# One step later for the pool maps of the sample-side first mixer stage of an eight-core decoder kernel

## The chip, the cores and the metric

The program runs on all 8 NeuronCores of one Trainium2 chip, each core on one eighth of the batch (one prompt sequence of 2048 positions and 16 of the 128 sample sequences of 8 positions). Nothing is exchanged between cores. The metric is device time in microseconds of the slowest core. Three runs of the kernel before gave 1500.83, 1502.24 and 1647.15 us, median 1502.24.

## The reference

Two trunk layers. The change lies in the first mixer, layer 0:

```
h = rmsnorm(x, norm_mix[l]) * (1 + sc1) + sh1
proj = h @ w_in0[e]                       # columns: a (pool), xin, bg, cg
ya, npool = pool_mixer(a, ...)            # per group g of 128 channels: mean over w = 2, 4, 8, 16 rows minus a,
                                          # then a 128x128 map w_pool[g], then a scale s_pool
yc, nconv = causal_dwconv(cg * xin, ...)  # width 3
yb = bg * yc
mix = jnp.concatenate([ya, yb], axis=-1) @ w_out0[e]
x = x + g1 * mix
```

After it come a ConvFFN, a spatial-gating mixer and a second ConvFFN, which the change does not touch.

## The kernel before

**Stages.** Each core takes its 2048 prompt positions in two halves, A and B. The stages run in the order m0A, m0B, f0A, f0B, m1A, m1B, f1A, f1B. An A stage also carries the 128 sample positions, so m0A is the only first mixer stage with samples (`st == 0`, in the plan `samp`); m0B is the same code with `st == 1`. Activations are held with channels on partitions; a projection of 128 channels is a chain of 8 matmuls of 128x128 by 512 positions for each 512 positions (16 in all), and for the samples 8 more of 128 columns.

**Work of m0A.** `mixer0` runs steps n = 0 to 7 in each engine's program. Steps 0 to 3 are the pool groups: `pool_main(g)` projects group g (called P0 to P3; P0 and P1 are made in the opening), ACT copies the result to a buffer E, DVE makes the trailing sums and the difference (`pool_diff(g)`, signalled by `d_made`) and writes it in bfloat16 to one of two halves of Y2 (`dbf_of(g)`, half g % 2). `pool_map(g)` (called S2b) is the map by w_pool: one matmul of 128 columns for the samples and two of 512. Steps 4 to 7 are the conv groups i = 0 to 3: `conv_main(i)` projects x, c and b (called x0, c0, b0, then x1, and so on), ACT evicts x to the one buffer E2, DVE multiplies c from PSUM by it, ACT starts the conv (`yinit`), DVE adds two taps and multiplies by b.

**What sets the order.** Every engine's program is written out by hand with the same loop over n, and each engine runs its own in order. `make_plan` walks the same loop ahead of time and numbers every use of PSUM and every weight piece. There are 3 PSUM pairs pp0 to pp2 (1024 columns) and 2 PSUM singles ps0 and ps1 (used for samples, sums and small products), handed out in turn: use n of a pair waits until use n - 3 is read, use n of a single until use n - 2 is read. Weight pieces go through 7 slots, wsl0 to wsl6; GpSimd issues the load of the next piece in order as soon as a slot's last piece has been used, at fixed points of its program (`tick`). The map weights w_pool hold one slot from the opening until the fourth map.

**Work woven in.** `feed` places other small work at set calls: in m0A the norm of half B (squares of xb into hb on ACT, their `sums` on PE at call 19, `trans` at 21, `bcast` at 23, then products bg on DVE and hb on ACT) and ten pieces of w_ada, called ada8 to ada17 here, each 16 matmuls of 17 columns into a PSUM single, which DVE adds into mod. ada8 to ada13 lie in conv group 2, ada14 at the end of step 6, ada15 to ada17 in step 7. The functions that the change and the prediction touch are `mixer0` in `make_plan`, `mixer0` and `pool_map` in the PE and ACT programs, and `pool_diff` and `conv_main` in the DVE program, which are not changed. Two waits matter: DVE's `pool_diff(g)` with g >= 2 waits before writing its half of Y2 until map g - 2 has run, and ACT's eviction of x0 waits for `pool_diff(2)`, because P2 is in E2.

Of the kernel before, what the change touches and what calls it, by code (L numbers as in the profile page):

```python
# [103 lines left out]
def conv_at(i, w):  # L104

    return 2 + (3 * i + w) // 2, (3 * i + w) % 2
# [48 lines left out]
def make_plan():  # L155
# [7 lines left out]
    def feed(s, f):  # L163
        steps, pieces = f.next()
        for x in steps:
            if x == "sums":
                pl.single(("sums", s))
            elif x == "trans":
                pl.single(("trans", s))
            elif x == "bcast":  # L170
                pl.pair(("bcast", s))
                if s in ("m0B", "f0B", "m1B", "f1B"):
                    pl.single(("bcast", s))
        for l, p in pieces:
            ada(l, p)
            pl.tick()
# [12 lines left out]
    def flush(s, samp):  # L189
        for mp in range(4):  # L190
            unit_a(CARRY[s] + (mp,), samp)
            pl.tick()
            unit_b(CARRY[s] + (mp,))
            pl.tick()

    def mixer0(s, samp):
        f = Feed(s)

        def pump():
            pl.tick()  # L200
            feed(s, f)

        def pool_main(g):
            if samp and g < 2:
                if g == 0:
                    pl.single(("P01", s))
                    pl.done(("in0", s, 0), "ps", ("P01", s))
                return
            if g % 2 == 0:
                pl.get(("in0", s, g // 2))  # L210
            pl.pair(("P", s, g))
            if samp:
                pl.single(("P", s, g))
            pl.tick()
            if g > 2 or samp:
                feed(s, f)
            if g % 2 == 1:
                pl.done(("in0", s, g // 2), "pp", ("P", s, g))
            pl.tick()
            if g > 2 or samp:  # L220
                feed(s, f)

        def conv_main(i):
            for w, nm in enumerate("xcb"):
                b, half = conv_at(i, w)
                if half == 0:
                    pl.get(("in0", s, b))
                pl.pair((nm, s, i))
                if samp:
                    pl.single((nm, s, i))  # L230
                pump()
                if half == 1:
                    pl.done(("in0", s, b), "pp", (nm, s, i))
                pump()

        for n in range(8):
            if n < 4:
                pool_main(n)
                if n >= 1:
                    pl.tick()  # L240
                    if n > 2 or samp:
                        feed(s, f)
            else:
                conv_main(n - 4)
            if n == 2 and not samp:
                flush(s, True)
            if 2 <= n < 6:
                g = n - 2
                if g == 0:
                    pl.get(("wpool", s))  # L250
                pl.pair(("S2b", s, g))
                if samp:
                    pl.single(("S2b", s, g))
                if g == 3:
                    pl.done(("wpool", s), "pp", ("S2b", s, 3))
            pl.tick()
            if n >= 2 or samp:
                feed(s, f)
        assert f.i == NFEED[s]
# [114 lines left out]
def build_program():  # L374
# [133 lines left out]
    def par(c0, n=1):  # L508
        return par_t[:, c0:c0 + n]
# [39 lines left out]
    def dbf_of(g):  # L549
        return Y2bf[:, (g % 2) * EW:(g % 2) * EW + EW]  # L550
# [155 lines left out]
    def pe_program(e):  # L706
# [6 lines left out]
        def pair(key):  # L713

            n = pl.pr[key]
            if n >= 3:
                e.wait_ge(pp_free[n % 3], n // 3)
            return PP[n % 3], pp_full[n % 3]

        def single(key):  # L720

            n = pl.ps[key]
            if n >= 2:
                e.wait_ge(ps_free[n % 2], n // 2)
            return bank_of(key)[0], ps_full[n % 2]

        def piece(spec):
            slot, gen = pl.piece[spec]
            e.wait_ge(w_full[slot], 16 * gen)
            return slot  # L730
# [4 lines left out]
        def h_half(st, slot, mm, pp, ti):  # L735
            return gemm(pp[:, ti * 512:(ti + 1) * 512], h_terms(st, slot, mm, ti * 512, 512))

        def h_samp(out, slot, mm, c0=0):
            return gemm(out[:, c0:c0 + 128], h_terms(0, slot, mm, 1024, 128))
# [108 lines left out]
        def mixer0(s, st):  # L848
            f = Feed(s)
            slots = {}  # L850

            def pool_main(g):
                if st == 0 and g < 2:
                    if g == 0:
                        slot = pl.piece[("in0", s, 0)][0]
                        out, full = single(("P01", s))
                        e.wait_ge(hs_made, 1)
                        h_samp(out, slot, 0, 0)
                        h_samp(out, slot, 1, 128).then_inc(full, 1)
                    return  # L860
                if g % 2 == 0:
                    slots["p"] = piece(("in0", s, g // 2))
                slot = slots["p"]
                if st == 0:
                    out, full = single(("P", s, g))
                    h_samp(out, slot, g % 2).then_inc(full, 1)
                pp, full = pair(("P", s, g))
                h_half(st, slot, g % 2, pp, 0)
                if g > 2 or st == 0:
                    feed(s, f)  # L870
                h_half(st, slot, g % 2, pp, 1).then_inc(full, 1)
                if g > 2 or st == 0:
                    feed(s, f)

            def pool_map(g):
                if g == 0:
                    slots["wp"] = piece(("wpool", s))
                wl = wsl[slots["wp"]][:, g * 128:(g + 1) * 128]
                e.wait_ge(d_made, 4 * SI[s] + g + 1)
                if st == 0:  # L880
                    out, full = single(("S2b", s, g))
                    gemm(out[:, 0:128], [(wl, dbf_of(g)[:, 1024:1152])]).then_inc(full, 1)
                pp, full = pair(("S2b", s, g))
                for ti in range(2):
                    last = gemm(pp[:, ti * 512:(ti + 1) * 512], [(wl, dbf_of(g)[:, ti * 512:(ti + 1) * 512])])
                last.then_inc(full, 1)

            def conv_main(i):
                for w, nm in enumerate("xcb"):
                    b, half = conv_at(i, w)  # L890
                    if half == 0:
                        slots["c"] = piece(("in0", s, b))
                    if st == 0:
                        out, full = single((nm, s, i))
                        h_samp(out, slots["c"], half).then_inc(full, 1)
                    pp, full = pair((nm, s, i))
                    h_half(st, slots["c"], half, pp, 0)
                    feed(s, f)
                    h_half(st, slots["c"], half, pp, 1).then_inc(full, 1)
                    feed(s, f)  # L900

            if st == 1:
                h_ready(s)
            for n in range(8):
                if n < 4:
                    pool_main(n)
                    if n >= 1 and (n > 2 or st == 0):
                        feed(s, f)
                else:
                    conv_main(n - 4)  # L910
                if n == 2 and st == 1:
                    flush(s)
                if 2 <= n < 6:
                    pool_map(n - 2)
                if n >= 2 or st == 0:
                    feed(s, f)

# [196 lines left out]
    def act_program(e):  # L1114
# [62 lines left out]
        def mixer0(s, st):  # L1177
# [36 lines left out]
            def pool_map(g):  # L1214
                if st == 0:
                    evict_samp(Rsamp(g), ("S2b", s, g), AF.Identity, scale=par(P_SPOOL + g))
                elif g == 0:
                    e.wait_ge(*full_of("pp", ("un", "m0A", None, 3, 1)))
                evict(Rslot(g, 0, 1024), ("S2b", s, g), AF.Identity, scale=par(P_SPOOL + g))
# [45 lines left out]
            for n in range(8):  # L1265
                if n < 4:
                    pool_main(n)
                    if n >= 1 and (n > 2 or st == 0):
                        feed(s, f)
                else:  # L1270
                    conv_main(n - 4)
                if 2 <= n < 6:
                    pool_map(n - 2)
                if n >= 2 or st == 0:
                    feed(s, f)

# [1248 lines left out]
```

## Time and profile before

| | before |
|---|---|
| median of the runs | 1502.24 us |
| the profiled execution, its own time | 1500.74 us |
| its span on the slowest core (core 7) | 1499.2 us |
| spans of the 8 cores | 1495.0 to 1499.2 us |
| PE busy | 1413.8 us, 94% |
| DVE busy | 1049.1 us, 70% |
| ACT busy | 792.7 us, 53% |
| GpSimd busy | 326.3 us, 22% |
| mean granted TensorE clock on core 7 | 0.984 |

The profile is of one execution. Its page gives busy times over the whole span; the stage m0A is only some 95 us of it, so the share of PE over the span does not tell what bounds that stage. For that the timeline of each engine is read between 60 and 150 us: a bracket behind a row is the engine's idle time just before it and what released it.

### The profile page before, as it was taken

The numbers are of one execution on the slowest core, as the hardware profiler recorded it, in microseconds if no ns is written. First come the engines' busy times: TensorE is split into PE (matmuls) and PEld (weight loads), VectorE is DVE, ScalarE is ACT, GpSimd is POOL, SyncE is SP. The second block draws the span as 40 slices with busy tenths as digits, with TensorE's granted clock in tenths as the row PEclk, the third lists the DMA queues.
The fourth block names the chain that finished last, engine by engine and source line by source line (L and its number), as shares of the span: only waits on it lengthen the run. The fifth ranks groups of instructions, "written<-read, shape, count | busy, mean of one in ns | idle before, by whom it ended". The sixth has DMA issues, their size and how long they took to land.

```text
span 1499.2 us, 26968 instructions; the slowest of 8 cores (1495.0 to 1499.2 us)
## 1 busy us (share of the span) xinstructions
PE 1413.8 (94%) x9234; PEld 735.5 (49%) x9234; DVE 1049.1 (70%) x1109; ACT 792.7 (53%) x970; POOL 326.3 (22%) x777
## 2 busy tenths in 40 slices
PE   1778989999999999999999999999999999999996
PEld 1334544455555544444457566445555544444444
DVE  1666558667689777769756535667868877767996
ACT  3345046457365555647544515536637663765553
POOL 2212112123132212223113002112213221221220
PEclk9989999999999999999999999999999999999998
DMA  9959658457666544655545733445444444444733
GB/s 210 201 133 149 114 87 133 84 100 130 116 113 105 102 69 77 117 87 94 100 79 81 134 55 62 81 79 100 76 76 87 90 75 75 83 71 95 160 56 113
DMA packets 62251, 151.71 MB, mean 101 GB/s; under 512 B 12962, under 2 KB 27938, under 8 KB 61604
## 3 DMA queue, kind: packets, MB, share of 16 engines
q0 software_dynamic: 33984, 120.34, 48.9%
q1 hardware_dynamic: 28132, 29.64, 6.4%
q8 instruction: 76, 1.25, 0.3%
q14 instruction: 59, 0.48, 0.1%
HBM read 252.42 MB, written 17.85 MB: 180 GB/s over the span
## 4 chain that ended last, share of the span: by engine, by line
PE 78%; DVE 7%; DMA 5%; issue 5%; ACT 4%; POOL 0%; DVEq 0%; ACTq 0%; SPq 0%; POOLq 0%
PE pp L710 71%; PE ps L710 6%; DVE Y L1450 3%; DMA wsl<-w_ada 3%; ACT Y L1116 2%; ACT E L1116 1%; DVE R L1453 1%; DMA xa<-xp 1%; DVE bg L1450 1%; DMA R<-stp 1%; DVE Y L1453 1%; ACT hb L1116 0%; ACT ha L1116 0%; DMA yp<-ha 0%; DVE xb L1450 0%
## 5 line engine op out<-in xcount | busy, mean ns | idle before, releaser
L1450 DVE SCALAR_TENSOR_TENSOR Y<-E,par_t,Y 128x1184 f32<-128x1184 f32 (+1 forms) x368 | 502.2, 1366 | 215.2 <-ACT Y L1116 156.0
L710 PE MATMUL pp<-ha,wsl 128*128 128x512 bf16 (+1 forms) x1840 | 426.7, 383 | 0.3
L710 PE MATMUL pp<-R,wsl 128*128 128x512 bf16 (+2 forms) x1928 | 421.8, 375 | 2.6 <-ACT rstd L1116 2.4
L710 PE MATMUL pp<-hb,wsl 128*128 128x512 bf16 x1792 | 399.7, 381 | 1.5 <-DVE xa L1450 0.8
L1116 ACT ACTIVATE E<-pp 128x1024 f32<-128x1024 f32 x192 | 196.2, 1022 | 307.3 <-PE pp L710 301.2
L710 PEld LDWEIGHTS pp<-R,wsl 128*128 128x128 bf16 x1928 | 185.0, 98 | 215.2 <-issue 4.9
L710 PEld LDWEIGHTS pp<-hb,wsl 128*128 128x128 bf16 x1792 | 174.1, 98 | 211.1 <-issue 8.4
L1116 ACT ACTIVATE Y<-E,par_t 128x1184 f32<-128x1184 f32 (+1 forms) x184 | 240.6, 1307 | 67.8 <-DVE R L1453 25.7
L710 PEld LDWEIGHTS pp<-ha,wsl 128*128 128x128 bf16 x1840 | 176.2, 99 | 191.5 <-issue 11.3
L1962 POOL COPY cffn<-E 128x2 f32<-128x2 f32 x176 | 84.5, 480 | 446.9 <-ACT E L1116 446.9
L1453 DVE TENSOR_TENSOR R<-Y 128x1184 bf16<-128x1184 f32 (+1 forms) x86 | 112.1, 1304 | 5.4 <-ACT Y L1116 5.3
L1116 ACT ACTIVATE Y<-Y 128x1184 f32<-128x1184 f32 (+1 forms) x88 | 97.8, 1111 | 18.0 <-DVE Y L1450 17.8
L1450 DVE SCALAR_TENSOR_TENSOR xa<-pp,mod,xa 128x1024 f32<-128x1024 f32 x64 | 79.8, 1278 | 32.0 <-PE pp L710 32.0
L1450 DVE SCALAR_TENSOR_TENSOR xb<-pp,mod,xb 128x1024 f32<-128x1024 f32 (+3 forms) x80 | 83.2, 1065 | 20.2 <-PE pp L710 20.2
L1116 ACT ACTIVATE Y<-pp 128x1024 f32<-128x1024 f32 x33 | 33.7, 1020 | 99.7 <-PE pp L710 68.3
L1958 POOL DMA_DIRECT2D wsl<-ffn_up x88 | 46.8, 532 | 171.4 <-PE pp L710 114.5
L710 PE MATMUL ps<-ha,wsl 128*128 128x128 bf16 x896 | 69.6, 222 | 5.2 <-ACT ha L1116 2.9
L710 PEld LDWEIGHTS ps<-ha,wsl 128*128 128x128 bf16 x896 | 58.6, 99 | 26.0 <-issue 6.9
L1116 ACT ACTIVATE E<-ps 128x128 f32<-128x128 f32 x92 | 24.4, 266 | 77.4 <-PE ps L710 73.2
L710 PE MATMUL ps<-sc_t,wsl 128*128 128x17 bf16 x768 | 26.9, 172 | 34.3 <-DMA wsl<-w_ada 34.2
L1116 ACT ACTIVATE hb<-xb 128x512 bf16<-128x512 f32 (+2 forms) x80 | 42.7, 577 | 23.1 <-DVE xb L1450 22.9
L1958 POOL DMA_DIRECT2D wsl<-w_ada x48 | 25.9, 541 | 117.0 <-PE pp L710 79.1
(128 smaller groups left out, 987.5 us busy)
## 6 DMA issues: line engine op xcount, KB each, us to landing
wsl<-ffn_up POOLq DMA_DIRECT2D x88, 512.0 KB, 5.7
wsl<-w_ada POOLq DMA_DIRECT2D x48, 512.0 KB, 9.4
wsl<-ffn_down POOLq DMA_DIRECT2D x32, 448.0 KB, 5.1
wsl<-w_in POOLq DMA_DIRECT2D x16, 512.0 KB, 14.8
wsl<-w_out POOLq DMA_DIRECT2D x16, 512.0 KB, 9.1
wsl<-ffn_down POOLq DMA_DIRECT2D x16, 512.0 KB, 5.6
wsl<-w_uv POOLq DMA_DIRECT2D x16, 512.0 KB, 6.6
o_ffn_s<-E SPq DMA_DIRECT2D x88, 80.0 KB, 4.9
```

The lines of the kernel that those rows point to most:

```text
L710: last = e.matmul(out, lhsT=l, rhs=r, start=start and i == 0, stop=stop and i == len(terms) - 1)
L1116: return e.activation(out=out, in_=in_, func=func, **kw)
L1450: return e.scalar_tensor_tensor(out=out, in0=in0, scalar=scalar, in1=in1, op0=op0, op1=op1)
L1453: return e.tensor_tensor(out=out, in0=in0, in1=in1, op=op)
L1958: e.dma_start(out=wsl[slot][:, 0:n], in_=src).then_inc(w_full[slot], 16)
L1962: return e.tensor_copy(out=out, in_=in_)
```

## The change

In m0A only, map g moves from the end of step g + 2 to the end of step g + 3, in the plan and in the PE and ACT programs. m0B and all later stages keep their order. Nothing is added or removed.

```
--- before.py
+++ after.py
@@ -244,8 +244,8 @@
                 conv_main(n - 4)
             if n == 2 and not samp:
                 flush(s, True)
-            if 2 <= n < 6:
-                g = n - 2
+            g = n - (3 if samp else 2)
+            if 0 <= g < 4:
                 if g == 0:
                     pl.get(("wpool", s))
                 pl.pair(("S2b", s, g))
@@ -910,8 +910,9 @@
                     conv_main(n - 4)
                 if n == 2 and st == 1:
                     flush(s)
-                if 2 <= n < 6:
-                    pool_map(n - 2)
+                g = n - (3 if st == 0 else 2)
+                if 0 <= g < 4:
+                    pool_map(g)
                 if n >= 2 or st == 0:
                     feed(s, f)
 
```

The ACT program has the same edit as the PE program.

On PE, the first place is the start of m0A. Rows in ha by 128x128 are the sample columns of a projection, rows of 128x512 x16 its prompt columns, and rows that read Y2 are maps; w_in pieces are in wsl2 (P2, P3), wsl5 (x0, c0) and wsl6 (b0). Before, from P2 to c0:

```order
L710 MATMUL ps0<-ha,wsl2 128x128 x8
L710 MATMUL pp0<-ha,wsl2 128x512 x16
L710 MATMUL ps1<-Y2,wsl3 128x128
L710 MATMUL pp1<-Y2,wsl3 128x512 x2
L710 MATMUL ps0<-ha,wsl2 128x128 x8
L710 MATMUL pp2<-ha,wsl2 128x512 x16
L710 MATMUL ps1<-Y2,wsl3 128x128
L710 MATMUL pp0<-Y2,wsl3 128x512 x2
L710 MATMUL ps0<-ha,wsl5 128x128 x8
L710 MATMUL pp1<-ha,wsl5 128x512 x16
L710 MATMUL ps1<-ha,wsl5 128x128 x8
L710 MATMUL pp2<-ha,wsl5 128x512 x16
```

With the change, from P2 to the sample columns of b0:

```order
L710 MATMUL ps0<-ha,wsl2 128x128 x8
L710 MATMUL pp0<-ha,wsl2 128x512 x16
L710 MATMUL ps1<-ha,wsl2 128x128 x8
L710 MATMUL pp1<-ha,wsl2 128x512 x16
L710 MATMUL ps0<-Y2,wsl3 128x128
L710 MATMUL pp2<-Y2,wsl3 128x512 x2
L710 MATMUL ps1<-ha,wsl5 128x128 x8
L710 MATMUL pp0<-ha,wsl5 128x512 x16
L710 MATMUL ps0<-ha,wsl5 128x128 x8
L710 MATMUL pp1<-ha,wsl5 128x512 x16
L710 MATMUL ps1<-ha,wsl6 128x128 x8
```

P3 is now ahead of the first map, and no map stands between c0 and b0 or between P3 and x0 but that one. The sample columns of b0 take the single ps1, whose last use was by x0.

On PE, the second place is the end of conv group 2: the second half of b2 (wsl0), ada12 to ada14 (rows in sc_t) and the start of x3. Before:

```order
L710 MATMUL ps1<-sc_t,wsl3 128x17 x16
L710 MATMUL pp0<-ha,wsl0 128x512 x8
L710 MATMUL ps0<-sc_t,wsl4 128x17 x16
L710 MATMUL ps1<-sc_t,wsl2 128x17 x16
L710 MATMUL ps0<-ha,wsl0 128x128 x8
```

With the change:

```order
L710 MATMUL ps0<-sc_t,wsl4 128x17 x16
L710 MATMUL pp2<-ha,wsl0 128x512 x8
L710 MATMUL ps1<-sc_t,wsl2 128x17 x16
L710 MATMUL ps0<-Y2,wsl3 128x128
L710 MATMUL pp0<-Y2,wsl3 128x512 x2
L710 MATMUL ps1<-sc_t,wsl5 128x17 x16
L710 MATMUL ps0<-ha,wsl0 128x128 x8
```

The fourth map now stands between ada13 and ada14, so ada14 takes the single of ada13 (ps1) and x3 that of the map. ada12 to ada14 come through slots 4, 2 and 5 instead of 3, 4 and 2.

On GpSimd, the loads of weight pieces behind the one of b2's and x3's weights (wsl0), with the number of the PSUM whose filling frees the slot. Before:

```order
L1958 DMA wsl0<-w_in0 128x2048 [waits pp_full1]
L1958 DMA wsl3<-w_ada 128x2048 [waits pp_full0]
L1958 DMA wsl4<-w_ada 128x2048 [waits ps_full1]
L1962 COPY csc<-E0 128x2 [waits pp_free0]
```

With the change:

```order
L1960 DMA wsl0<-w_in0 128x2048 [waits pp_full0]
L1960 DMA wsl4<-w_ada 128x2048 [waits ps_full0]
L1964 COPY csc<-E0 128x2 [waits pp_free2]
```

Before, the second load (ada12) goes into the slot that the fourth map frees right after b1; with the change that slot is still held, and ada12 goes into the slot that ada8 frees. Each of the loads behind it goes one release later, in the same order, until the first piece of m0B takes the map's slot.

## Rows read from the trace of the kernel before

**Rows 1.** The profile's page: span; busy us, share, instructions by engine

```profile
span 1499.2 us, 26968 instructions; the slowest of 8 cores (1495.0 to 1499.2 us)
PE 1413.8 (94%) x9234; PEld 735.5 (49%) x9234; DVE 1049.1 (70%) x1109; ACT 792.7 (53%) x970; POOL 326.3 (22%) x777
```

**Rows 2.** Timeline of PE, core 7: start, length, work [idle before <-releaser]

```profile
67.44 0.27 PE L710 MATMUL ps<-Y,wsl 128*128 128x128 bf16 x1 [4.16 <-DVE Y L1453]
...
69.22 5.68 PE L710 MATMUL pp<-ha,wsl 128*128 128x512 bf16 x16
...
79.57 3.62 PE L710 MATMUL pp<-ha,wsl 128*128 128x512 bf16 x16
...
83.47 3.62 PE L710 MATMUL pp<-ha,wsl 128*128 128x512 bf16 x16
...
97.09 0.99 PE L710 MATMUL ps<-ones_bf,hb 128*128 128x1 bf16 x32 [5.62 <-ACT R L1116]
...
100.68 5.31 PE L710 MATMUL pp<-ha,wsl 128*128 128x512 bf16 x16
...
113.33 0.23 PE L710 MATMUL ps<-Y,wsl 128*128 128x128 bf16 x1
...
113.83 0.61 PE L710 MATMUL ps<-ha,wsl 128*128 128x128 bf16 x8
...
128.64 0.55 PE L710 MATMUL ps<-sc_t,wsl 128*128 128x17 bf16 x16 [0.47 <-DMA wsl<-w_ada]
131.98 0.58 PE L710 MATMUL ps<-sc_t,wsl 128*128 128x17 bf16 x16 [2.79 <-DMA wsl<-w_ada]
132.55 1.01 PE L710 MATMUL ps<-ha,wsl 128*128 128x128 bf16 x8
...
144.34 0.55 PE L710 MATMUL ps<-sc_t,wsl 128*128 128x17 bf16 x16 [0.43 <-DMA wsl<-w_ada]
```

**Rows 3.** Timeline of ACT, core 7, three rows of m0A

```profile
81.19 0.28 ACT L1116 ACTIVATE E<-ps 128x128 f32<-128x128 f32 x1 [3.90 <-DVE Y L1453]
...
94.17 1.37 ACT L1116 ACTIVATE Y<-E,par_t 128x1184 f32<-128x1184 f32 x1 [4.17 <-DVE Y L1453]
...
129.19 3.93 ACT L1116 ACTIVATE hb<-bg,mod 128x512 bf16<-128x512 f32 x6
```

**Rows 4.** Timeline of DVE, core 7, four rows of m0A

```profile
82.69 0.29 DVE L1453 TENSOR_TENSOR E<-ps,E 128x128 f32<-128x128 f32 x1 [1.71 <-ACT E L1116]
83.43 1.23 DVE L1453 TENSOR_TENSOR E<-pp,E 128x1024 f32<-128x1024 f32 x1 [0.45 <-PE pp L710]
...
92.28 1.23 DVE L1450 SCALAR_TENSOR_TENSOR Y<-Y,E 128x1024 bf16<-128x1024 f32 x1 [0.17 <-DVE R L1453]
...
132.22 0.18 DVE L1453 TENSOR_TENSOR mod<-ps,par_t 128x34 f32<-128x34 f32 x1
```

**Rows 5.** Timeline of PE, core 0, as in rows 2

```profile
85.68 0.61 PE L710 MATMUL ps<-ha,wsl 128*128 128x128 bf16 x8 [0.44 <-ACT R L1116]
```

**Rows 6.** Timeline of GpSimd, core 7: loads of ada12 and ada13

```profile
114.55 0.53 POOL L1958 DMA_DIRECT2D wsl<-w_ada  x1 [0.56 <-PE pp L710]
117.10 0.53 POOL L1958 DMA_DIRECT2D wsl<-w_ada  x1 [2.03 <-PE ps L710]
```

**Rows 7.** DMA issues: KB, us to landing; loads at 94.81, 114.55, 126.97 us

```profile
wsl<-w_ada POOLq DMA_DIRECT2D x1, 512.0 KB, 7.4
...
wsl<-w_ada POOLq DMA_DIRECT2D x1, 512.0 KB, 9.6
...
wsl<-w_ada POOLq DMA_DIRECT2D x1, 512.0 KB, 17.1
```

**Rows 8.** Windows: PE, PEld, DVE, ACT, POOL busy; PEclk, DMA share, GB/s

```profile
68.00:72.00 4.00, 4.00 (x17) 2.01 (x16) 3.45 (x5) 1.46 (x3) 0.78 (x1) 0.50 1.00 292
...
104.00:108.00 4.00, 2.00 (x9) 0.69 (x7) 1.55 (x4) 0.33 (x1) 0.00 (x0) 0.99 0.00 0
...
116.00:120.00 4.00, 4.00 (x54) 2.53 (x53) 3.68 (x7) 1.92 (x5) 2.47 (x5) 1.00 0.91 139
```

More of the change, by code:

```diff
@@ L246, in mixer0 @@
                 flush(s, True)
-            if 2 <= n < 6:
-                g = n - 2
+            g = n - (3 if samp else 2)
+            if 0 <= g < 4:
                 if g == 0:
@@ L912, in mixer0 @@
                     flush(s)
-                if 2 <= n < 6:
-                    pool_map(n - 2)
+                g = n - (3 if st == 0 else 2)
+                if 0 <= g < 4:
+                    pool_map(g)
                 if n >= 2 or st == 0:
@@ L1271, in mixer0 @@
                     conv_main(n - 4)
-                if 2 <= n < 6:
-                    pool_map(n - 2)
+                g = n - (3 if st == 0 else 2)
+                if 0 <= g < 4:
+                    pool_map(g)
                 if n >= 2 or st == 0:
```

## The prediction

> **What bounds the kernel now.** I read the page first, then the timelines of PE, ACT and DVE over the stage m0A, then GpSimd's loads and their landings. The page shows a kernel that PE bounds: 1413.8 us of a span of 1499.2 us [rows 1]. So a microsecond counts only where PE is idle, and m0A is such a place. On core 7, the slowest, PE stands still there five times: 4.16 us in front of the first map, 5.62 us in front of the sums, 0.47 and 2.79 us in front of ada13 and ada14 and 0.43 us in front of ada17 [rows 2]. (A sixth, behind c1, only follows the sums.) The reader is to see what ends each. The first ends when DVE has made `pool_diff(0)`. The second is said to end by ACT, but ACT had itself sat idle 4.17 us until DVE finished `pool_diff(3)` [rows 3]: the squares and the read of a PSUM single are queued behind the conv start on ACT. The last three end when weight pieces land. So the stage is a chain: DVE's four differences, then ACT, the sums, c1, b1, then the loads that b1 sets off, whose queue is full from then on (share 0.00 in 104 to 108 us, 0.91 in 116 to 120 us [rows 8]). PE is the bound of neither part, and after m0A it is the bound again, so what the chain gains or loses stays in the time.
>
> **The change, part by part.** No instruction is added or removed; each map stays 0.50 us of PE (113.33 to 113.83) [rows 2].
>
> *P3 ahead of the first map.* P2 ends where the first gap begins, at 67.44 - 4.16 = 63.28. A projection with its samples takes 83.47 - 79.57 = 3.90 us, so P3 now fills the gap and ends at about 67.2, and the first map runs at 67.4, as before [rows 2]. The idle 4.16 us are gone, and so is the slow P3 behind them: its 16 matmuls took 5.68 us where others take 3.62 [rows 2], at a granted clock of 0.50 from 68 to 72 us, that is at the lower level of 1.2 GHz [rows 8]. x0 runs from about 68.0 to 71.9 and c0 to about 75.8; before, c0 ended at 79.57 + 3.62 = 83.2. PE is 7.4 us ahead here.
>
> *Where that stall goes.* To b0. Its sample columns need the PSUM single of x0, which ACT reads at 81.19 to 81.47 because that eviction waits for `pool_diff(2)` [rows 3]. In core 0 this wait is there already, 0.44 us [rows 5]. So PE now idles from 75.8 to about 81.6, 5.8 us, and is only 1.4 us ahead when b0 starts (before: 83.03). The gap is as long as those behind which c1 took 5.31 us and P3 5.68 us at the clock's lower level [rows 2]. I take b0 as slow: its samples 1.0 us (the row at 132.55) and 5.3 to 5.7 us for the rest, so it ends at 87.9 to 88.3 instead of 87.1. Then the second map, 0.5 us, and x1, 3.9 us: 92.3 to 92.7 instead of 97.09 - 5.62 = 91.5. The sums start at 97.09, so x1 still has about 4 us to spare, and the work that covers b0's loss is DVE's `pool_diff(3)`.
>
> The Trainium skill, page "TensorE: Matmul & The Clock Gate", part 1 on the HAM clock gate, speaks against this step: an idle array falls to 1.2 GHz and has to earn 2.4 GHz back by work, so one long gap moved elsewhere still costs its slow matmuls. By its section on the back-to-back issue gap, 512 columns take 427 ns each at 1.2 GHz; an estimate from that is 6.8 us for the 16 of b0, which would then end at 89.4, against 87.9 to 88.3 by the rows. By either, the sums do not move.
>
> *DVE.* `pool_diff(2)` needs map 0, done at 68. `pool_diff(3)` writes at 92.28 and now needs map 1, done at 88.4 to 88.8: no wait, with over 3 us in hand [rows 4]. There is one small gain: DVE waited 0.45 us for c0 on core 7 [rows 4], and c0 is now long done. So on core 7 `pool_diff(3)`, ACT's conv start, the sums, c1, b1 and the first of the late loads come 0.45 us sooner. On a core like core 0, where b0 had to wait for ACT and c0 was therefore done, the gain is nothing.
>
> *ACT.* The same evictions in another order. The maps' ones are one map later in each place where a map stood already, so what is queued behind them (the squares ahead of the sums) is queued behind as much as before. Nothing.
>
> *The loads.* w_pool keeps its slot until the fourth map, one step longer. ada12 is issued when ada8 is done, at 117.10 instead of 114.55, and so on, each load 2 to 3 us later in the same order [rows 6]. A queue that is full does not mind: the load issued at 126.97 took 17.1 us to land, a lone one 7.4 us [rows 7], so there is some 10 us of queue by then. The thin place is the start. Before, ada12 landed at 114.55 + 9.6 = 124.2; issued at 117.10 and landing as a lone one it comes at 124.5. That is +0.3 us. From below it costs nothing, as the first load fills the engines alone; from above the whole 2.55 us, if each load simply lands as much later as it is issued. I take +0.2, since a lone load's 7.4 us is the nearer row.
>
> *The fourth map and ada14.* The map's 0.50 us leave the place behind b1, where the third now stands, and come behind ada13, into the 2.79 us that PE waits for ada14: free. But ada14 now takes the single of ada13, which DVE reads at 132.22 to 132.40, behind bg products [rows 4]. Before, x3 waited for that read and started at 132.55. Now ada14 does (132.1 after the 0.45 us gain), and x3 comes behind its 16 matmuls, at most 132.55 - 131.98 = 0.57 us [rows 2]. The other half of it, the map's single, is read by ACT after four of its six hb products, at 129.19 + 2.6 = 131.8 [rows 3], in time. So x3 starts at 132.6, as before, on core 7; on a core without the gain it is up to 0.57 us late, most of which the wait for ada17 (0.43 us here) swallows where there is one [rows 2].
>
> *Sum.* Core 7: ada17 lands at 144.34 - 0.45 + 0.2, so PE leaves m0A 0.25 us sooner; a core like core 0 lands between 0 and 0.5 us late. The profiled execution took 1500.74 us; with -0.25 + 0.05 for another core now being slowest, 1500.5. The median shown is 1.5 us above the profiled execution, so 1502.0 us. A measurement of this kernel tells about 2% from no change, 30 us, and this is far within.
>
> **The rivals.**
> - *The load queue runs thin.* The later issue passes through to ada13 and all loads behind it, up to the full 2.55 us, and PE waits longer for ada13, ada14 and ada17. For it: the three waits end with landings, so nothing covers them. Against: 7.4 us for a lone load. Time 1502.24 + 2.6 = 1504.8 us. It decides as soon as ada12 lands over 0.5 us late. Chance 0.10.
> - *Slower by a late b0.* If the clock stayed low through b0, the map and x1, these would take up to twice as long (7.8, 1.0 and 7.8 us): b0 to 89.4, map to 90.4, x1 to 98.2, that is 1.1 us behind the sums' 97.09, more on a core that is late in any case. It decides when x1 ends after 96.6. Against: P3's 5.68 and c1's 5.31 us are well under twice 3.62, so the clock came back within 16 matmuls both times [rows 2]. 1503.4 us. Chance 0.05. The skill's clock rule names the same mechanism.
> - *The clock is won.* PE's idle time in front of the sums falls from 5.62 to about 4 us; if c1 then runs at 3.62 instead of 5.31 us, b1 and the loads come 1.7 us sooner still: 1500.0 us. Against: P3 was slow behind only 4.16 us, and the sums give PE little to do. Chance 0.07.
> - *Something over 2%.* It would take 30 us in a stage whose five waits are 13.5 us in all: a gain of that size is out, a loss needs a wait that no row shows. 0.01 each.
>
> That the change does not do what it says can be left aside: the order of PE shows the maps one step later. The forecast itself has 0.76.
>
> **The numbers.** 1502.0 us. The range goes from 1499 (clock won, and a microsecond for the executions' own spread: 1500.83 and 1502.24) to 1505.5 (thin queue plus 0.7), which leaves about 1 in 10 out. Faster by over 2%: 0.01; within 2%: 0.98; slower: 0.01.
>
> **What would show it.** Right if PE has no gap of 4 us before the first map but one of 5 to 6 us in front of b0's samples, released by ACT; if b0's 16 matmuls take over 5 us; if the sums' start on core 7 is 0.2 to 0.6 us sooner, with less idle before; if ada12 lands within 0.5 us of before and the map lies inside the wait for ada14. Wrong if the sums start later, if DVE waits for PE in front of `pool_diff(3)`'s last product, or if the waits for w_ada pieces grow by over 1 us in sum.

## The result, and the profile after

The changed kernel has a median of 1516.63 us (22 executions, 1498.97 to 1765.03), the kernel before, run beside it, 1502.26 us (22 executions). The ratio of the comparable executions is 1.0057 [1.0036, 1.0078]: within 2%, but outside the predicted range. Eight executions of the changed kernel and four of the kernel before are left out of the comparison: in seven of the eight all four cores of a die ran for long at a lower clock (cores 4 to 7 at a mean of 0.811 to 0.814 in that of 1765.03 us), and the eighth, of 1528.21 us, had three pairs of cores 15 us longer or more, the kind of delay told next. Of the other 14 of the changed kernel, six took 1498.97 to 1504.20 us (mean 1501.7; the 18 of the kernel before: 1501.5), and eight had what is called a **step** here: both cores of one or more of the pairs 0-1, 2-3, 4-5 and 6-7 were 15 us longer than the rest, with a mean granted clock of 0.969 in place of 0.985. The 18 comparable executions of the kernel before had no step. So there are two questions: did the order do what the prediction said, and where do the steps come from?

The profiled execution had no step; it took 1503.41 us, and its slowest core was core 5. The timelines below are of core 7, as in the rows of before. Its page, with the rows that answer to [rows 1]:

```profile
span 1501.9 us, 26968 instructions; the slowest of 8 cores (1496.1 to 1501.9 us)
PE 1417.7 (94%) x9234; PEld 736.5 (49%) x9234; DVE 1049.0 (70%) x1109; ACT 792.4 (53%) x970; POOL 323.8 (22%) x777
```

The timeline of PE on core 7 after the change, against [rows 2]:

```profile
67.82 0.22 PE L710 MATMUL ps<-Y,wsl 128*128 128x128 bf16 x1
...
68.76 3.62 PE L710 MATMUL pp<-ha,wsl 128*128 128x512 bf16 x16
...
80.05 1.01 PE L710 MATMUL ps<-ha,wsl 128*128 128x128 bf16 x8 [3.77 <-ACT E L1117]
80.85 5.86 PE L710 MATMUL pp<-ha,wsl 128*128 128x512 bf16 x16
86.55 0.22 PE L710 MATMUL ps<-Y,wsl 128*128 128x128 bf16 x1
...
95.03 0.95 PE L710 MATMUL ps<-ones_bf,hb 128*128 128x1 bf16 x32 [3.93 <-ACT R L1117]
...
98.62 5.52 PE L710 MATMUL pp<-ha,wsl 128*128 128x512 bf16 x16
...
107.43 3.62 PE L710 MATMUL pp<-ha,wsl 128*128 128x512 bf16 x16
110.98 0.62 PE L710 MATMUL pp<-rstd,sel 32*128 32x128 bf16 x8
...
126.61 0.22 PE L710 MATMUL ps<-Y,wsl 128*128 128x128 bf16 x1
...
130.74 0.58 PE L710 MATMUL ps<-sc_t,wsl 128*128 128x17 bf16 x16 [3.49 <-DVE mod L1455]
131.17 1.01 PE L710 MATMUL ps<-ha,wsl 128*128 128x128 bf16 x8
```

The reader is to see four things. The first map starts at 67.82 with no idle time ahead of it, and the matmuls behind it take 3.62 us, where they took 5.68. The idle time now stands in front of b0's samples (3.77 us, ended by ACT), and b0's 16 matmuls take 5.86 us. The sums still wait for ACT, 3.93 us in place of 5.62. The fourth map lies between ada13 and ada14, and ada14 now waits for DVE's read of ada13's single (3.49 us, with the map inside), no longer for its load (2.79 us). The row at 107.43 is b1; on core 1 of the same execution it is slow:

```profile
108.36 4.59 PE L710 MATMUL pp<-ha,wsl 128*128 128x512 bf16 x16
```

The timelines of ACT, DVE and GpSimd on core 7, against [rows 3], [rows 4] and [rows 6]:

```profile
79.63 0.28 ACT L1117 ACTIVATE E<-ps 128x128 f32<-128x128 f32 x1 [9.26 <-DVE Y L1455]
...
92.11 1.37 ACT L1117 ACTIVATE Y<-E,par_t 128x1184 f32<-128x1184 f32 x1 [3.33 <-DVE Y L1455]
```

```profile
81.13 0.29 DVE L1455 TENSOR_TENSOR E<-ps,E 128x128 f32<-128x128 f32 x1 [1.71 <-ACT E L1117]
81.37 1.23 DVE L1455 TENSOR_TENSOR E<-pp,E 128x1024 f32<-128x1024 f32 x1
...
90.22 1.23 DVE L1452 SCALAR_TENSOR_TENSOR Y<-Y,E 128x1024 bf16<-128x1024 f32 x1 [0.17 <-DVE R L1455]
...
130.41 0.19 DVE L1455 TENSOR_TENSOR mod<-ps,par_t 128x34 f32<-128x34 f32 x1
```

```profile
111.60 0.59 POOL L1960 DMA_DIRECT2D wsl<-w_in  x1 [11.48 <-PE pp L710]
115.30 0.53 POOL L1960 DMA_DIRECT2D wsl<-w_ada  x1 [3.12 <-PE ps L710]
```

DVE waits nowhere for a map: its last product has the same 0.17 us ahead of it as before, and the 0.45 us of waiting for c0 are gone. ada12's load is issued 3.70 us behind the load at 111.60. From the view of the issues of DMA (KB, us to landing) it landed in 6.0 us:

```profile
wsl<-w_ada POOLq DMA_DIRECT2D x1, 512.0 KB, 6.0
```

For the comparisons below, one moment of each profiled execution is used: where the output projection behind m0A starts on PE (its first row `ps<-R,wsl`), as a mean over the eight cores. Before, in three profiled executions, it is at 157.68, 157.40 and 157.77 (mean 157.6); in the changed kernel, in seven without a step, at 157.70, 158.74, 158.19, 158.39, 158.88, 158.71 and 158.40 (mean 158.4). So at this point the executions without a step are 0.8 us behind.

### The profile page after: what moved, and what is told of

The parts are those of the page before. It is cut to its first block, busy times and chain, and to the rows that moved or that the text cites. A ratio compares the mean times of both kernels' runs of the same rounds, so it can differ in the third digit from the quotient of the medians.

```text
span 1501.9 us, 26968 instructions; the slowest of 8 cores (1496.1 to 1501.9 us)
## 1 busy us (share of the span) xinstructions
PE 1417.7 (94%) x9234; PEld 736.5 (49%) x9234; DVE 1049.0 (70%) x1109; ACT 792.4 (53%) x970; POOL 323.8 (22%) x777
## 4 chain that ended last, share of the span: by engine, by line
PE 77%; DVE 8%; issue 5%; ACT 5%; DMA 3%; POOL 0%; DVEq 0%; ACTq 0%; SPq 0%; POOLq 0%
PE pp L710 71%; PE ps L710 6%; DVE Y L1452 3%; ACT Y L1117 2%; DMA wsl<-w_ada 2%; DVE Y L1455 1%; ACT E L1117 1%; DVE R L1455 1%; DMA xa<-xp 1%; DVE bg L1452 1%; ACT ha L1117 1%; DMA R<-stp 1%; ACT hb L1117 0%; DVE xb L1452 0%; DVE ha L1452 0%
```

## The experiments

Eighteen runs were made, in eight groups, each group on one chip beside the kernel before. The letters of theories are explained in each expectation. "Without a step" is a mean over the executions in which no pair had one.

### The change in halves

*The changed kernel again* (no edit):

> The changed kernel once more. What is to be explained: beside executions at 1499 to 1504 us it had many at 1515 to 1518 us, in which both cores of a pair (0 and 1, 2 and 3, 4 and 5 or 6 and 7) took 1512 to 1517 us at a mean granted clock of 0.969 instead of 0.985, the other cores 1495 to 1499 us. Theory A (clock): the steps are stretches of one pair at a lower granted clock, set off by something in the changed order; this run has such executions again, median 1515 us or so, and if the profiled execution is one of them its windows show a stretch of some 50 to 130 us at a clock under 1.0 on that pair alone. Theory B (chain): the time is waits that grew, in loads or in reads of PSUM; then such an execution shows more idle time of PE at a full clock.

*Maps 0 and 1 late, maps 2 and 3 both behind b1:*

```diff
+MAPS = {3: (0,), 4: (1,), 5: (2, 3)}
...
-                g = n - (3 if st == 0 else 2)
-                if 0 <= g < 4:
+                for g in maps_at(st == 0, n):
                     pool_map(g)
```

> In the first stage maps 0 and 1 come one step later as in the change, maps 2 and 3 both at the end of conv group 1, so that the slot of w_pool comes free where it did before and the loads keep their old order. Theory A1 (the early part, P3 ahead of map 0 and the gap of 4 to 5 us moved in front of b0, sets off the steps): median 1515 us, steps of 15 us on pairs. Theory A2 (the late part: loads one release later, map 3 between ada13 and ada14): no steps, 1501 to 1503 us. Theory B (chain): within 1 us of before.

*Maps 0 and 1 at their old places, 2 and 3 late:*

```diff
+MAPS = {2: (0,), 3: (1,), 5: (2,), 6: (3,)}
...
-                g = n - (3 if st == 0 else 2)
-                if 0 <= g < 4:
+                for g in maps_at(st == 0, n):
                     pool_map(g)
```

> In the first stage maps 0 and 1 stay where they were before, maps 2 and 3 come one step later as in the change, with its order of loads. Theory A1 (early part): no steps, 1501 to 1503 us. Theory A2 (late part): median 1515 us with steps of 15 us on pairs. Theory B (chain, through the loads or the read of ada13): PE in front of ada14 or ada17 waits longer, up to 1503 to 1505 us, in all executions and on all cores alike.

Measured: the changed kernel 1.0001 [0.999, 1.0011], with no step in 9 comparable executions; the early half 1.003 [1.0005, 1.0055]; the late half 1.0011 [0.9975, 1.0047]. The early half had 1 step in 7, the late half 1 in 6: the changed kernel had none here, so neither half could be given the blame. Without a step: 1502.95, 1505.15 and 1502.26 us, before 1502.37.

The early half costs more than the whole, because two maps in a row leave PE with a new wait. From its timeline of PE, core 0:

```profile
112.63 0.61 PE L718 MATMUL ps<-ha,wsl 128*128 128x128 bf16 x8
115.64 3.34 PE L718 MATMUL pp<-ha,wsl 128*128 128x512 bf16 x8 [2.40 <-ACT rstd L1124]
```

x2 takes the PSUM pair of the broadcast of rstd, as the two maps hold the other two pairs, and ACT has not read it yet: PE waits 2.40 us, and the 8 matmuls behind take 3.34 us in place of 1.89. Its output projection starts at 161.27, 3.7 us behind the kernel before. That is this schedule's own price. The late half holds w_pool's slot as long as the change does, and so moves every load as the change does; its output projection starts at 157.35, where the kernel before has 157.6. The later loads cost nothing: the rival of the thin queue falls. One thing more differs in it: no map stands ahead of the sums, so their first row does not wait for ACT's read of a map's single. It starts at 88.9 (mean of the cores, three executions) in place of 95.5, and c1 starts at 98.3 in place of 99.2.

### What holds the sums, and what b0's slow matmuls cost

*The conv start of group 0 on ACT behind the squares and the map's eviction* (in the changed kernel and in the kernel before), so that ACT does these while DVE makes the last difference:

```diff
                 evict(bgs[i % 2][:, 0:1024], ("b", s, i))
-                if i == 0:
+                if i == 0 and st == 1:
                     yinit()
                 feed(s, f)
+                return yinit if i == 0 and st == 0 else None
...
                 if n >= 2 or st == 0:
                     feed(s, f)
+                if late is not None:
+                    late()
```

> The changed kernel, with ACT's conv start of group 0 in the first stage put behind the last four squares of the norm and the map's eviction, instead of ahead of them. Chain theory (the sums wait for DVE's last pool difference only because the squares are queued behind the conv start on ACT): the sums start some 4 us sooner than at 95.3 us, the output projection of the first stage (first matmul out of R into ps) some 3 to 5 us sooner than the 157.7 to 158.7 us of the changed kernel, and the kernel takes 1498 to 1500 us. Now x1 comes last before the sums, so b0's later start counts, and this kernel is 0.5 to 1.5 us slower than the same edit on the kernel before. Rival (DVE bounds the stretch anyway, through its taps and its product with c1): sums sooner, output projection within 1 us of 158, time unchanged.

> The same edit on the kernel before. Chain theory: sums some 4 us sooner, output projection of the first stage at 153 to 154 us instead of 157.5, time 1497.5 to 1499 us, 0.5 to 1.5 us faster than on the changed kernel. Rival (DVE bounds): both at about the time of the kernel before.

*The gap in front of b0 filled*: the changed kernel with 16 more matmuls there, whose result b0 overwrites:

```diff
+                    if st == 0 and i == 0 and nm == "b":
+                        pp, full = pair((nm, s, i))
+                        for ti in range(2):
+                            h_half(st, slots["c"], half, pp, ti)
                     if st == 0:
                         out, full = single((nm, s, i))
```

> The changed kernel with 16 matmuls of 512 columns more in the new gap in front of b0 of the first stage, into the PSUM pair that b0 then starts anew: 3.5 us of work in a gap of 3.3 to 5.3 us, so that the array stays busy. My step that b0 is slow because of the gap: b0's 16 matmuls take 3.6 us instead of 4.7 to 5.9. My step that this is covered: sums, output projection (157.7 to 158.7 us) and time are the same within 0.7 us. Rival (b0's lateness counts): 1 to 2 us sooner. On the steps of 15 us: if a long gap on all cores at once set them off, none here.

*DVE's last difference shorter*: the changed kernel, which leaves out the sums of group 3's samples:

```diff
-                    c3 = slides(e3, 23, sps, g, 3)
+                    c3 = e3 if g == 3 else slides(e3, 23, sps, g, 3)
```

> The changed kernel, leaving out the four sample sums of the last pool group on DVE (4 x 0.55 us and a wait of 0.2): sample outputs of that group are not computed rightly. Chain theory (DVE's last difference sets the sums, c1, b1 and the loads behind them): sums 2.2 us sooner (93 instead of 95.3), output projection 2 us sooner, time 2 us less than that of the changed kernel, about 1500. Rival (the loads or ACT set the end of the stage): output projection moves by less than 0.7 us.

Measured on one chip, before 1503.34 us without a step: squares first 0.9966 [0.9943, 0.9989] in the changed kernel and 0.9969 [0.9944, 0.9993] in the kernel before (1499.37 and 1499.82 us); gap filled 1.001 [0.9975, 1.0045] (1502.61); shorter difference 0.998 [0.996, 0.9999] (1501.11).

PE of the filled kernel, core 5, then ACT of the changed kernel with the squares first, core 7:

```profile
79.96 0.61 PE L710 MATMUL ps<-ha,wsl 128*128 128x128 bf16 x8 [0.69 <-ACT E L1123]
80.40 3.62 PE L710 MATMUL pp<-ha,wsl 128*128 128x512 bf16 x16
...
94.94 0.99 PE L710 MATMUL ps<-ones_bf,hb 128*128 128x1 bf16 x32 [5.70 <-ACT R L1123]
```

```profile
88.77 1.14 ACT L1117 ACTIVATE hb<-xb 128x512 bf16<-128x512 f32 x2
89.81 0.36 ACT L1117 ACTIVATE R<-ps,par_t 128x128 bf16<-128x128 f32 x1
90.06 1.12 ACT L1117 ACTIVATE R<-pp,par_t 128x1024 bf16<-128x1024 f32 x1
91.05 1.16 ACT L1117 ACTIVATE hb<-xb 128x512 bf16<-128x512 f32 x2
92.87 1.37 ACT L1117 ACTIVATE Y<-E,par_t 128x1184 f32<-128x1184 f32 x1 [0.66 <-DVE Y L1459]
```

With the gap filled, b0 runs in 3.62 us on six of the eight cores (0.3 to 2.2 us of the gap remain), and what it saves comes back as a longer wait in front of the sums (5.70 us, where the changed kernel has 5.06 on that core). The sums start at 95.42 in the mean of the cores, against 95.52 in the changed kernel, and the output projection at 158.58 against 158.4. So b0's slow matmuls are covered, as predicted. The squares-first kernels show what held the sums: ACT sat idle ahead of the conv start (3.33 us above) with squares and an eviction queued behind it. Done first, they bring the sums from 95.5 to 91.4 (mean of the cores) and the output projection to 154.5, for 3.5 to 4 us. This version beats the kernel before, and it needs nothing of the change. That the edit would be worth 0.5 to 1.5 us more on the kernel before was wrong: 1499.82 us there, 1499.37 in the changed kernel, too close to tell apart. A shorter difference brings the sums to 93.8 and the output projection to 157.09, which confirms DVE's last difference as their limit.

### Is the step the kernel's, the chip's, or chance?

The changed kernel and the kernel before, unedited, as kernels of their own on more chips:

> The changed kernel a third time. In its second measurement not one of 9 undisturbed executions had a step of 15 us on a pair of cores, and the ratio was 1.0001; in the first 9 of 15 had one. Theory A (the steps come from the change): here too executions at 1515 us, and more of them than of the kernel before in the same call. Theory C (the steps are a limit on a pair's clock that any of these kernels meets, more often on some chips and at some times): as many steps here as in the kernel before, and the executions without one at 1500 to 1505 us, the same as before within 1 us.

> The kernel before, measured as if it were a change. Theory A (the steps come from the change): no steps, ratio 1.000. Theory C (any kernel meets them): steps as often as in the changed kernel of this call, on a share of executions that this chip sets; if it is high, the ratio of this kernel to itself misses 1.000 by some 0.003.

> The changed kernel once more, to count steps of 15 us on pairs of cores and, if the profiled execution has one, to see where in the span it lies. Theory A (the change makes them likely): more than half of the executions of the changed kernel have one and hardly any of the kernel before, as in its first measurement. Theory C (a limit on the clock that any of these kernels meets now and then): about 1 in 20 undisturbed executions of either kernel; without them the changed kernel takes 0 to 1 us more than before.

> The changed kernel on one more chip. Theory A (the change makes steps of 15 us on pairs of cores likely): over half of its executions have one. Theory C (any kernel meets them now and then): none to two of some ten undisturbed executions, and the others within 1 us of the kernel before.

> The kernel before, measured beside the changed one in the same call. Theory A: no steps. Theory C: steps as often as in the changed kernel of this call; without them ratio 1.000 within 0.001.

> The changed kernel on a further chip. Theory A2 (the change makes steps of 15 us on pairs of cores likely, but only on some chips): on a chip like that of the first measurement more than half of its executions have one and the kernel before has none. Theory C (steps belong to the chip's clock limit and fall on either kernel): none to two in ten in both; without them 0 to 1 us more than before. If the profiled execution has a step, its windows show a stretch of 50 to 130 us at a lower granted clock on one pair and nowhere else.

In comparable executions, those with a step over all, and the means without one (the kernel before counted with its own label where it had one; after_r2 to after_r7 ran on chips 0, 1, 15, 10, 9 and 1, a_again on chip 4, and of the first measurement the chip is not known; the expectation of after_r2 says 9 of 15 for the first, as it counts the execution of 1528.21 us too):

| measurement | ratio [95%] of the changed kernel | changed, steps | before, steps | without a step, us |
|---|---|---|---|---|
| first | 1.0057 [1.0036, 1.0078] | 8 of 14 | 0 of 18 | 1501.71, 1501.51 |
| a_again | 1.0001 [0.999, 1.0011] | 0 of 9 | 1 of 23 | 1502.95, 1502.37 |
| after_r2 | 0.9988 [0.9953, 1.0023] | 0 of 8 | 3 of 26 | 1503.76, 1502.66 |
| after_r3 | 0.9986 [0.9957, 1.0015] | 0 of 10 | 2 of 14 | 1502.99, 1502.90 |
| after_r4 | 0.9997 [0.9974, 1.0019] | 0 of 9 | 2 of 33 | 1503.71, 1503.04 |
| after_r5 | 1.0057 [1.0026, 1.0089] | 5 of 9 | 0 of 13 | 1502.68, 1500.93 |
| after_r6 | 0.9999 [0.9976, 1.0022] | 0 of 8 | 2 of 25 | 1503.22, 1502.54 |
| after_r7 | 0.9997 [0.9976, 1.0017] | 0 of 10 | 1 of 20 | 1502.98, 1502.64 |

Two things follow. The step is not the changed kernel's alone: the kernel before has it too, in 11 of these 172 executions (12 of 202 with the group of the experiments above). But in two measurements out of eight the changed kernel has it in 13 of 23 executions while the kernel before, run beside it on the same chip, has it in 0 of 31. That is hardly chance. In the other six measurements the changed kernel has it in 0 of 54, and the kernel before in 11 of 141. Frequent steps were seen only with this order of work, and only in some measurements. Whether that goes by the chip or by its state at the time is open, since neither of those two measurements was repeated on its chip. Without a step the changed kernel was slower in all eight, by 0.1 to 1.8 us, 0.7 in the mean.

The profiled execution of after_r5 had a step, and so shows where it lies. Its view of the cores:

```profile
core 0: 1512.4 us, clock 0.969
core 1: 1514.9 us, clock 0.967
core 2: 1497.7 us, clock 0.985
core 3: 1499.0 us, clock 0.984
```

Windows of PE in that execution, first core 0, then core 2 (us, PE busy, granted clock, DMA share, GB/s):

```profile
80.00:82.00 2.00, 2.00 (x6) 0.50 0.88 256
82.00:84.00 2.00, 2.00 (x8) 0.67 1.05 208
84.00:86.00 2.00, 1.95 (x17) 1.00 1.04 213
86.00:88.00 2.00, 2.00 (x11) 0.94 0.96 223
88.00:90.00 2.00, 1.92 (x8) 0.81 0.27 86
...
246.00:248.00 2.00, 2.00 (x10) 0.81 1.09 219
248.00:250.00 2.00, 2.00 (x24) 0.93 1.03 207
250.00:252.00 2.00, 2.00 (x17) 1.00 1.10 193
```

```profile
82.00:84.00 2.00, 2.00 (x10) 0.99 1.01 210
84.00:86.00 2.00, 2.00 (x17) 1.00 1.09 205
86.00:88.00 2.00, 2.00 (x11) 1.00 1.01 212
88.00:90.00 2.00, 1.01 (x5) 1.00 0.56 160
...
246.00:248.00 2.00, 2.00 (x11) 1.00 1.03 160
```

On core 0 the clock comes back from the lower level (0.50, 1.2 GHz) to the upper one (1.00, 2.4 GHz) inside b0, behind the new gap. At 87.4 us it falls to 0.81, between the two levels, and is granted no more than that (0.50 behind idle time) until 248.7 us. Core 1 does the same 0.2 us earlier at both ends, so both are held for the same 161.3 us. No other profiled execution has such a stretch on any core. Cores 2 and 3, on the same die, are granted 1.00 where these have 0.81. What it costs is seen in the same work on both, the output projection's groups on core 0 and on core 2:

```profile
164.29 8.57 PE L710 MATMUL pp<-R,wsl 128*128 128x512 bf16 x31
...
173.75 8.57 PE L710 MATMUL pp<-R,wsl 128*128 128x512 bf16 x31
```

```profile
158.86 7.07 PE L710 MATMUL pp<-R,wsl 128*128 128x512 bf16 x32
...
166.66 7.07 PE L710 MATMUL pp<-R,wsl 128*128 128x512 bf16 x32
```

One such round takes 173.75 - 164.29 = 9.46 us in place of 7.80. Core 0 is already 5.3 us late at the first of them (163.24 against 157.96) and 11.9 us behind the four (201.05 against 189.16), and the clock is at 1.00 from 249 us on. This is a step: 161 us at no more than 0.81. It is the one step that a trace shows; that the others lie in the same place is not known.

The Trainium skill, page "TensorE: Matmul & The Clock Gate", part 1, warns of a peak-current limiter that takes a whole die to 13/16 of the clock once three of its cores run dense matmuls, and holds it there while the load lasts. The 0.81 in these rows is that ratio, and the execution of 1765.03 us above, with all four cores of a die at it, agrees with the page. The rest does not, and the measurement decides: most executions, with all eight cores dense in matmuls (PE 94% busy), have a mean clock of 0.98 to 0.99, and in this step only a pair of the die's four cores is held, and it is released at 248.7 us, though PE is as busy afterwards (1232 us of the 1249 from 249 to 1498 us, at 1.00).

### Does the new gap in front of b0 set the steps off?

The step begins some 4 us after the clock came back behind that gap, so of the last five runs three took the gap away, by filling it and by keeping the late half alone, beside the changed kernel:

> The changed kernel again, as the reference of this measurement. On two chips so far over half of its executions had a step: both cores of a pair about 15 us longer, with a mean granted clock of 0.969, where the kernel before had none; on four chips it had none. In one profiled execution that had a step, the granted clock of cores 0 and 1 fell to 0.81 at 87.3 us, a few us after both had come back from 0.50 behind the gap in front of b0's samples, and stayed there to 249 us. Theory A (the gap in front of b0 and the clock's return behind it set the step off): if this chip is of the first kind, steps in about half of the executions here, and few in gap_filled_r2. Theory B (steps belong to the chip, and the changed kernel has no special part in them): as many steps in the kernel before, run on the same chip. On a chip without steps: a ratio of 0.998 to 1.002, and the theories stay untested.

> The changed kernel with 16 more matmuls in the gap in front of b0's samples, so that b0 runs at the full clock on most cores; their result is overwritten. Theory A: where after_r6 has steps, this kernel has clearly fewer, since on most cores the clock neither falls nor returns there; its undisturbed time without steps is that of the kernel before within 2 us. Theory C (another part of the change, the order of the loads or of the maps, sets the steps off): as many steps as in after_r6. On a chip without steps: 1502 to 1504 us.

> Maps 0 and 1 of the first stage at their old places, 2 and 3 one step late, as in late_only: no gap in front of b0, but the changed order behind b1 and of the loads. Theory A: no steps, where after_r6 has them. Theory C with the cause behind b1 or in the loads: as many steps as in after_r6. Without steps: 1501 to 1504 us.

> The changed kernel once more, as the reference of this measurement. It had steps (a pair of cores 15 us longer at a mean granted clock of 0.969) in over half of its executions in two measurements and in almost none in five. If this chip is of the first kind: steps in about half of the executions, none or few in the kernel before. Otherwise a ratio of 0.998 to 1.002.

> Maps 0 and 1 of the first stage at their old places, 2 and 3 one step late: in its profile no core's clock falls in front of b0. Theory A (the gap in front of b0 and the clock's return behind it set the steps off): no steps, where after_r7 has them. Theory C (the order behind b1 or of the loads does): as many steps as in after_r7. On a chip without steps: 1500 to 1503 us, a ratio of 0.997 to 1.001, and the theories stay untested.

Measured: in neither group did the changed kernel have a step (0 of 8 and 0 of 10), so neither theory was tried. The gap-filled kernel had a ratio of 1.0011 [0.9988, 1.0034] and 1 step in 11, after 2 in 10 in its first measurement; steps come in kernels with most of the gap filled too. The late half had 0.9988 [0.9967, 1.001] and 0.9987 [0.9969, 1.0005], no step in 22 executions (1 in 6 in its first measurement), and a clock of 1.00 through b0 on every core. Without a step it took 1501.78 and 1501.98 us, where the kernel before took 1502.54 and 1502.64: 0.7 us less, within the intervals of no difference.

## Why the prediction was wrong

- *P3 ahead of the first map.* Right: the 4 us of idle time and the slow P3 are gone (67.82, no idle; 3.62 us), and on no core of that execution is PE idle in front of the first map.
- *The stall goes to b0.* Right in kind and place, on every core: idle in front of b0's samples, ended by ACT. It is 3.77 us long on core 7 and 3.3 to 5.7 us over the cores of the eight profiled executions of the changed kernel, where 5.8 us were predicted. b0's matmuls took 5.86 us on core 7 and 4.73 on core 5, against 5.3 to 5.7 predicted; over the 64 cores they took 4.5 to 6.1 us, but 3.62 us on two of them, behind gaps of 3.7 and 3.9 us. The Trainium skill, page "TensorE: Matmul & The Clock Gate", part 1, says that an idle array falls to 1.2 GHz; 62 of the 64 cores agree. The estimate of 6.8 us from its figures was too long. The slow b0 costs nothing: with the gap filled the sums start at the same time.
- *DVE.* Right that it waits for no map, and that c0's wait goes. Right also that the gain reaches the sums on core 7. There they start 97.09 - 81.19 = 15.90 us after ACT's read of x0's samples, and with the change 95.03 - 79.63 = 15.40 us after it. The other 1.56 us by which they came sooner lie ahead of that read and are the difference of two executions. But those 15.40 us (15.39 to 15.43) are found on every core of the eight profiled executions of the changed kernel, and before the change too, on 23 of the 24 cores of three executions: the wait for c0 that the change takes away stood on one core of one execution. So the term is mis-sized for the kernel as a whole. The sums start at 95.52 us in the mean of the cores in seven changed executions and at 95.50 in three before: 0.0 in place of up to 0.45. The same count confirms that DVE's chain sets the sums, whatever b0 does.
- *Between the sums and the broadcast of rstd* the prediction had nothing. There the changed kernel loses 0.5 us (111.87 against 111.34, means of the cores). Most of it is in b1. Its 16 matmuls take 3.62 us, or 4.5 to 5.3 us where the clock has fallen to the lower level again: on 3 of 24 cores before, on 21 of 56 in the changed kernel. These counts are too few to say that the change is the cause. The late half has 8 of 24; its broadcast comes at 110.75 because its c1 starts 0.9 us sooner.
- *The loads.* Nearly right: on core 7 ada12 lands 3.70 + 6.0 = 9.7 us after the issue of the load ahead of it, against 1.15 + 9.6 = 10.75 before, -1.05 us where I had +0.2. One core misleads here too: over the 24 cores of three executions of each kernel the mean is 10.3 us with the change and 10.5 before (8.3 to 12.7), so the later issue is made up for by a shorter flight. There is no wait for it. The rival of the thin queue is out.
- *The fourth map and ada14.* Right: it lies inside the wait for ada14, whose releaser is now DVE's read of ada13's single (130.41 + 0.19, then ada14 at 130.74). Counted from the broadcast of rstd, x3 starts after 131.17 - 110.98 = 20.19 us, before after 132.55 - 112.78 = 19.77: 0.42 late, of the 0.57 allowed. Over the cores, from the broadcast to the output projection, it is 0.3 us.
- *The sum.* The forecast was -0.25 to +0.5 us; executions without a step say +0.7 in the mean of the eight measurements, of the sign I gave to the cores without the gain. The median missed the forecast by 1516.63 - 1502.0 = 14.6 us, of which this is under 1 us.
- *The step of the prediction that failed* is the last: that what does not change the chain of m0A leaves the executions' spread as it was, "a microsecond for the executions' own spread: 1500.83 and 1502.24". The spread is part of what the order changes. I treated the clock as something that falls in a gap and comes back, and weighed only b0's own length. The page of the profile has only the mean clock of a slice, and its profiled execution had no step, so nothing in [rows 8] showed the third value, 0.81. The runs showed in its place steps of 15 us on pairs of cores, in 8 of the 14 comparable executions. Of the rivals none named it, and the range left only about 1 in 10 outside. Without steps the forecast would have looked right: in the six measurements in which the changed kernel had none, its median was 1503.4 to 1504.9 us, inside the range.

What stays open: which feature of the changed order sets the frequent steps off, and why only in two measurements. The gap in front of b0 is the nearest in time, in one trace of one step; its removal was only tried where the steps were rare. It is argued and not shown.

## What to carry to other kernels

Moving a stall does not remove it, and where the chain behind runs through one engine with a queue in order, look at what stands idle there: here ACT's conv start kept finished inputs waiting, and a few lines that put them first gave 3.5 us, where moving the maps gave nothing. A wait seen on the slowest core of one profile may stand on no other core: count it over all cores, and measure from the event ahead of it, before it goes into a sum. When a median jumps and the profiled execution does not, list the spans and clocks of all cores in all executions before you explain it; a gain or loss that comes in whole steps of 15 us on pairs of cores is no wait of the program. And measure on more than one chip: the same kernel was 1.0057 twice and 1.000 within its interval six times.

## What the runs showed of the hardware

- A pair of cores was held at a granted clock of at most 0.81 for 161.3 us each (87.4 to 248.7 us on core 0, 0.2 us earlier at both ends on core 1), while the other pair of the die had 1.00 in the same work. It cost 15 us.
- It happens in 11 of 172 comparable executions of the kernel before, and in 13 of 23 of the changed kernel in two measurements, against 0 of 54 in six: how often it comes depends on the order of work together with the chip or its state at the time.
- Behind idle gaps of 3.3 to 5.7 us, 16 matmuls took 4.5 to 6.1 us in place of 3.62, on 62 of 64 cores.
- A weight load issued 2.56 us later, counted from the load ahead of it, landed at nearly the same time: 6.6 us in flight in place of 9.3, in the mean of 24 cores of each kernel.
